# Normed rows of the second RMSNorm in natural column order, the permutation into quarters made by their stores

**Profiler page.** How to read it: one execution, slowest core, us unless ns; L and a number is a source line. 1 busy time by engine, 2 the same in 40 slices (tenths; PEclk the granted TensorE clock), 3 DMA queues, 4 the chain that set the end, 5 groups by cost and what they waited for, 6 DMA issues and landing times.

```text
span 1903.6 us, 31250 instructions
## 1 busy us (share of the span) xinstructions
PE 1822.6 (96%) x11336; PEld 1625.5 (85%) x11336; DVE 1486.2 (78%) x2317; ACT 1052.3 (55%) x1493; POOL 458.3 (24%) x417
## 2 busy tenths in 40 slices
PE   6999999998999999999979999999999999999996
PEld 6888878887679988767869999999999999999985
DVE  4444788999777677988777888888888888888887
ACT  4334337896761433388435566555666665555564
POOL 1000002222850100044232233332223333322221
PEclk9999999999999989999989999999999999999998
DMA  6323230000033422301446877777777777777876
GB/s 215 106 100 127 95 116 1 2 1 23 29 110 119 189 98 85 115 1 40 149 190 211 275 257 262 253 256 253 261 265 268 260 258 255 257 248 260 320 257 246
DMA packets 63780, 325.15 MB, mean 171 GB/s; under 512 B 9360, under 2 KB 15632, under 8 KB 33488
## 3 DMA queue, kind: packets, MB, share of 16 engines
q1 hardware_dynamic: 46640, 265.55, 39.7%
q0 software_dynamic: 17056, 58.47, 9.9%
HBM read 287.55 MB, written 34.87 MB: 169 GB/s over the span
## 4 chain that ended last, share of the span: by engine, by line
PE 82%; DVE 11%; ACT 4%; issue 3%; DMA 1%; SPq 0%; POOL 0%; POOLq 0%; DVEq 0%; ACTq 0%
PE psum L2657 21%; PE psum L2183 11%; PE psum L2185 10%; PE psum L2184 10%; PE psum L2658 9%; PE psum L2403 3%; PE psum L2676 3%; PE psum L2677 3%; PE psum L2366 2%; PE psum L2367 2%; PE psum L2384 2%; DVE wlo L1392 1%; PE psum L2514 1%; PE psum L2615 1%; DVE conv_acc L1581 1%
## 5 line engine op out<-in xcount | busy, mean ns | idle before, releaser
L2657 PE MATMUL psum<-xT,whi 128*128 128x384 f32 x1024 | 296.5, 361 | 4.0 <-DVE ye_p L2160 3.2
L2657 PE MATMUL psum<-xT,whi_x 128*128 128x384 f32 x1024 | 293.7, 359 | 0.0
L2658 PE MATMUL psum<-xT,wlo 128*128 128x192 f32 x1024 | 257.6, 252 | 0.0
L2658 PE MATMUL psum<-xT,wlo_x 128*128 128x192 f32 x1024 | 256.4, 250 | 0.0
L2085 DVE TENSOR_TENSOR wlo_x<-wraw_x,whi_x 128x2048 fp32r<-128x2048 f32 x96 | 219.6, 2287 | 45.0 <-ACT whi_x L1332 44.6
L2183 PE MATMUL psum<-ht_hi,whi 128*128 128x512 f32 (+1 forms) x624 | 237.6, 381 | 10.7 <-DVE ht_lo L1414 6.6
L2085 DVE TENSOR_TENSOR wlo<-wraw,whi 128x2048 fp32r<-128x2048 f32 x94 | 214.9, 2286 | 27.6 <-ACT whi L1332 27.6
L2185 PE MATMUL psum<-ht_hi,wlo 128*128 128x512 f32 (+1 forms) x624 | 235.1, 377 | 0.0
L2184 PE MATMUL psum<-ht_lo,whi 128*128 128x512 f32 (+1 forms) x624 | 235.0, 377 | 0.0
L2657 PEld LDWEIGHTS psum<-xT,whi 128*128 128x128 f32 x1024 | 194.0, 189 | 5.8 <-issue 5.0
L2658 PEld LDWEIGHTS psum<-xT,wlo 128*128 128x128 f32 x1024 | 197.2, 193 | 0.5
(11 more groups left out here) (410 smaller groups left out, 4274.0 us busy)
## 6 DMA issues: line engine op xcount, KB each, us to landing
wraw<-moe_chunks SPq DMA_DIRECT2D x96, 1024.0 KB, 5.1
wraw_x<-moe_chunks SPq DMA_DIRECT2D x96, 1024.0 KB, 6.4
wraw<-w_in_chunks SPq DMA_DIRECT2D x36, 1024.0 KB, 4.9
wraw<-w_out_chunks SPq DMA_DIRECT2D x8, 1024.0 KB, 5.5
xin<-x POOLq DMA_DIRECT2D x12, 512.0 KB, 5.3
acc_scratch<-x POOLq DMA_DIRECT2D x12, 512.0 KB, 3.0
h_scratch<-h POOLq DMA_DIRECT2D x12, 512.0 KB, 4.0
fin<-acc_scratch SPq DMA_DIRECT2D x11, 512.0 KB, 6.8
```

The costliest lines, as they stand in the source:

```text
L2657: mm(bank[:, 0:2 * TOK], hi[:, k, cols], xT[:, k, :], start=(k == 0), stop=False)
L2658: last = mm(bank[:, 0:TOK], lo[:, k, cols], xT[:, k, 0:TOK], start=False, stop=(k == KT - 1))
```

**Timings so far.**

| what | value |
|---|---|
| time, median of 3 runs | 1901.31 us (1899.09 to 1901.61) |
| the profiled execution's own time | 1905.39 us |
| span of its profile | 1903.6 us |
| TensorE (PE) busy | 1822.6 us, 96% |
| VectorE (DVE) busy | 1486.2 us, 78% |
| ScalarE (ACT) busy | 1052.3 us, 55% |
| GpSimd (POOL) busy | 458.3 us, 24% |
| DMA packets | 63780, of which 9360 under 512 B |
| queue of GpSimd's transfers (q0) | 17056 packets, 58.47 MB, 9.9% of 16 engines' span |

**Reference program.**

```python
def rmsnorm(x, g):
    xf = x.astype(jnp.float32)
    y = xf * lax.rsqrt(jnp.mean(xf * xf, axis=-1, keepdims=True) + RMS_EPS)
    return (y * g.astype(jnp.float32)).astype(x.dtype)
...
def expert_choice_ffn(x, w_router, w_gate, w_up, w_down):
    b, s, d = x.shape
    t = b * s
    cap = CAPACITY_FACTOR * t // N_EXPERTS
    xf = x.reshape(t, d)
    logits = jnp.einsum('td,de->te', xf, w_router, preferred_element_type=jnp.float32)
    aff = jax.nn.softmax(logits, axis=-1)
    gate, idx = lax.top_k(aff.T, cap)
    xe = xf[idx]
    hid = jax.nn.silu(jnp.einsum('ecd,edf->ecf', xe, w_gate)) * jnp.einsum('ecd,edf->ecf', xe, w_up)
    ye = jnp.einsum('ecf,efd->ecd', hid, w_down) * gate[..., None].astype(x.dtype)
    out = jnp.zeros_like(xf).at[idx.reshape(-1)].add(ye.reshape(-1, d))
    return out.reshape(b, s, d)
...
            h = rmsnorm(x, norm1_g[l])
            x = x + token_mixers(h, w_in[l], lam_qk[l], attn_sub_g[l], conv_w[l], conv_b[l], dt_bias[l],
                                 a_log[l], d_skip[l], ssm_norm_g[l], w_out[l], lam_init)
            h = rmsnorm(x, norm2_g[l])
            x = x + expert_choice_ffn(h, w_router[l], w_gate[l], w_up[l], w_down[l])
        return rmsnorm(x, final_g)
```

**Patch.** VectorE makes a tile's normed rows with one operation over 1024 columns in their natural order. The router's weights stay as they are loaded, so their permutation and its semaphore go. The store of a tile's normed rows becomes four DMAs, one for each quarter: each takes 8 pieces of 32 columns (128 bytes) from each of the 128 rows and writes them side by side in HBM. `h_scratch` holds the same as before. The semaphore of a row buffer now counts 80 for a tile (five DMAs) where it counted 32 (two).

```diff
--- before.py
+++ after.py
@@ -225,7 +225,6 @@
         gcur_p = at("gcur_p", o + 2.85, [64, 1])
         si_s = at("si_s", o + 3.0, [P, 1], U32)
         si_p = at("si_p", o + 3.05, [64, 1], U32)
-        router2 = at("router2", S0 + 2, [P, KT, NE])
         pmark2 = at("pmark2", o + 3.3, [1, 8])
         fi_p = at("fi_p", o + 3.45, [64, 1], U32)
         w_dt = at("w_dt", o + 3.6, [P, KT, 32], F32R)
@@ -311,7 +310,7 @@
         idx_ready, cur_ready = sem("idx_ready"), sem("cur_ready")
         xs_in, xp_in = sem("xs_in"), sem("xp_in")
         x_turned, xhi_done, xlo_done = sem("x_turned"), sem("xhi_done"), sem("xlo_done")
-        router_done, quarters_done = sem("router_done"), sem("quarters_done")
+        quarters_done = sem("quarters_done")
         tile_done, red_done, silu_done, hm_done = sem("tile_done"), sem("red_done"), sem("silu_done"), sem("hm_done")
         hhi_done, hlo_done = sem("hhi_done"), sem("hlo_done")
         ys_done, tp_done, yp_done = sem("ys_done"), sem("tp_done"), sem("yp_done")
@@ -624,14 +623,6 @@
             load_tile(0)
             load_tile(1)
             pool.dma_start(gain[:, :], gains[0]).then_inc(gain_in, 16)
-            pool.wait_ge(fixed_in, 32)
-            for q in range(4):
-                for b_ in range(4):
-                    own.step(pool.tensor_copy(
-                        router2[32 * b_:32 * b_ + 32, 2 * q:2 * q + 2, :],
-                        p_("router")[32 * q:32 * q + 32, :].rearrange("p (h k n) -> p h k n", h=2, k=4)[:, :, b_, :]))
-            own.wait()
-            pool.tensor_copy(p_("router"), router2[:, :, :].rearrange("p k n -> p (k n)")).then_inc(router_done, 1)
             for s, (t0, nt, blocks, cap) in enumerate(SEQS):
                 ph = 7 * s
                 L = nt * P
@@ -802,14 +793,18 @@
                     t = t0 + j
                     pool.wait_ge(h2_done, t + 1)
                     if t >= 4:
-                        pool.wait_ge(rows_out[t % 4], 32 * (t // 4))
+                        pool.wait_ge(rows_out[t % 4], 80 * (t // 4))
                     pool.dma_start(acc_dram[t * P:(t + 1) * P, :], x2[:, j, :]).then_inc(rows_out[t % 4], 16)
-                    pool.dma_start(h2_dram[t * P:(t + 1) * P, :], h2[:, t % 4, :]).then_inc(rows_out[t % 4], 16)
+                    for q in range(4):
+                        pool.dma_start(
+                            h2_dram[t * P:(t + 1) * P, 256 * q:256 * q + 256].rearrange("r (k c) -> r k c", c=32),
+                            h2[:, t % 4, :].rearrange("p (k q c) -> p k q c", q=4, c=32)[:, :, q, :]
+                            ).then_inc(rows_out[t % 4], 16)
                 if s == 0:
                     load_tile(10)
                     load_tile(11)
                 for i in range(4):
-                    pool.wait_ge(rows_out[i], 32 * (t0 + nt) // 4)
+                    pool.wait_ge(rows_out[i], 80 * (t0 + nt) // 4)
                 pool.memset(mark[0:1, 0:1], 0.0).then_inc(phase_pool, 1)
                 if s:
 
@@ -1572,8 +1567,6 @@
                             dve.wait_ge(col_out, NM * b + i + 1)
                             if i == 1:
                                 dve.wait_ge(h_turned, 2 * (t0 + nt))
-                            if 8 * s + i == 0:
-                                dve.wait_ge(router_done, 1)
                             if 8 * s + i >= 2:
                                 dve.wait_ge(conv_act, 8 * s + i - 1)
                             own.link(ts(acc[:, 0:L], xbc[:, i, 0:L], p_("conv_w", 5 * i), None, ALU.mult))
@@ -1924,16 +1917,10 @@
                         dve.wait_ge(rms2_done, t + 1)
                         own.link(dve.reciprocal(small[:, 3, j:j + 1], small[:, 2, j:j + 1]))
                         if t >= 4:
-                            dve.wait_ge(rows_out[t % 4], 32 * (t // 4))
+                            dve.wait_ge(rows_out[t % 4], 80 * (t // 4))
                             dve.wait_ge(h2_turned, 2 * (t - 3))
-                        for q in range(4):
-
-                            def of_quarter(ap):
-                                return ap.rearrange("p (k q c) -> p k q c", q=4, c=32)[:, :, q, :]
-
-                            ins = stt(out=h2[:, t % 4, 256 * q:256 * q + 256].rearrange("p (k c) -> p k c", c=32),
-                                      in0=of_quarter(x2[:, j, :]), scalar=small[:, 3, j:j + 1],
-                                      in1=of_quarter(gain2[:, :]), op0=ALU.mult, op1=ALU.mult)
+                        ins = stt(out=h2[:, t % 4, :], in0=x2[:, j, :], scalar=small[:, 3, j:j + 1], in1=gain2[:, :],
+                                  op0=ALU.mult, op1=ALU.mult)
                         ins.then_inc(h2_done, 1)
                     if i < nt:
                         dve.wait_ge(ss2_done, t0 + i + 1)
@@ -2608,8 +2595,6 @@
                         keep_busy(pb[5][:, BLK // 2:BLK], 1)
                     if i >= 3:
                         j = i - 3
-                        if t0 + j == 0:
-                            pe.wait_ge(router_done, 1)
                         pe.wait_ge(h2T_out, 2 * (t0 + j) + 2)
                         for k in range(KT):
                             last = mm(pb[4][:, j * NE:(j + 1) * NE], h2T[:, (t0 + j) % 2, k, :],
```

**Estimate beforehand.** At the output projection's end TensorE was taken as busy, fed by VectorE, with small-piece stores ending both stages late: plus 40 us and plus 30 us, less about 2 us of VectorE gain, gave 1968 us, range 1918 to 2045.

**Outcome.** Change in run time: +0.2%.

The changed kernel takes 1904.7 us (median of 20 runs, 1902.97 to 1909.2) against 1901.55 us (20 runs, 1898.0 to 1906.32): the ratio is 1.002, 95% interval 1.0014 to 1.0027, so about 3.2 us slower, 2.7 to 5.1 us by the interval. The forecast was 1968 us.

What follows compares the result with a forecast made beforehand.

Steps and rivals of the forecast that it cites:

- 40 us for the sample's stage: End of the eight-tile stage: piecewise stores end near 722 us, delaying the next stage's first transfer from 682: plus 40 us.
- 30 for the prompt's: End of the four-tile stage: stores end near 1009 us, where the mark stood at 977: plus 30 us.
- 2 us that VectorE gains: Normed rows: one operation replaces four, 0.5 to 0.7 us a tile, counted for three of twelve tiles, about 2 us.
- the price of a piece on the 16 engines: Normed-row stores: 128 B pieces estimated at 40 ns each, 2.6 us a store, 10 us a tile.
- The strongest counter-case: Both stage ends: under 12 ns a piece, stores fit the tile's time; about 1899 us; faster by over 0.2% given 0.05.

**Why the prediction was wrong.**

**Its direction was right and its size far off.** It said that the stores in small pieces would end both stages late and cost about 68 us, 40 us for the sample's stage and 30 for the prompt's less 2 us that VectorE gains, and the kernel is 3.2 us slower. The main cause is the tail of the prompt's stage, four tiles, from the first normed tile to the router's phase: GpSimd issues the piecewise stores for 16.45 us, its mark comes 3.9 us after the last of them, and VectorE, ready before, waits 4.92 us for it. The tail was 18.5 to 18.7 us in two profiles of the kernel before and is 22.2 us. With the prompt's rows alone stored whole it was 17.3 us; with four stores a tile kept, but in 1 KB pieces, 17.3 us too, and that kernel took 0.9991 of the time before (0.9982 to 0.9999). So the pieces of 128 B cost 4.9 us there, the tail without them is 1.2 to 1.4 us shorter than before, and the difference of 3.5 to 3.7 us lies within the 2.7 to 5.1 us measured. Part of the 1.2 to 1.4 is the clock's, as said below.

**The sample's stage feels the stores a little.** Nothing of the size of the 40 us is there. But with the sample's rows in 128 B pieces VectorE waited for GpSimd's mark at the end of that stage in all five kernels, 0.99 us in the changed one and 0.17 to 2.85 in the other four, and in neither profile of the kernel before nor with 1 KB pieces. From the first normed tile to the router's phase these five took 41.6 to 41.9 us, the kernel before 41.9 and 39.9, the one with 1 KB pieces 40.4: the wait was shortest, 0.17 us, in the one of the five whose TensorE clock had stood low the longest (a mean of 0.83 from 660 to 700 us). With the prompt's rows alone stored whole the kernel took 2.8 us more (0.8 to 3.9) than with 1 KB pieces in both stages, though the prompt's tails are equal, which a cost of the sample's stores would explain. The changed kernel, though, took 5.3 us more than the one with 1 KB pieces, of which the prompt's tail is 4.9, and that leaves about half a microsecond for it. So what the sample's stage costs, between nothing and 3 us, stays open; no run changed its stores alone.

**The step that failed is the price of a piece on the 16 engines.** It was read as 56 ns and then taken as 40 ns, from two loads of 1 KB pieces, one of 1024 pieces (5.6 us to landing) and one of 512 (3.8 us). But the larger load also moved 512 KB more. A plain 512 KB store kept the 16 engines for 1.3 us in the kernel before (the queue had 51.8% of them over 20 us with eight such stores), so by that price most of the 1.8 us between the two loads was bytes, and the pieces were priced with it. With no large stores beside it, a store of 1024 pieces of 128 B takes 0.55 us of all engines (46.5% of 19 us for 16 stores), which with 64 pieces on each engine is 8.6 ns a piece, and 0.66 us with the large stores between (65.3% of 24 us, less four times 1.3, over 16). The forecast had 2.6 us. Against 0.32 us for the same 128 KB in large pieces it is a factor of 1.7 to 2, not of 8.

**How the pieces travel shows in the packets.** The rows of the window 955 to 982 us, first before, then after:

```profile
DMA packets 1187, 4.49 MB, mean 166 GB/s; under 512 B 128, under 2 KB 128, under 8 KB 1152
```

```profile
DMA packets 1365, 4.38 MB, mean 162 GB/s; under 512 B 320, under 2 KB 320, under 8 KB 1344
```

Eight DMAs gave 128 small packets before and twenty gave 320 after, 16 for each DMA. What is left under 8 KB is 1024 packets in both (1152 less 128, 1344 less 320), for the same eight times 512 KB: 4 KB each, whether the pieces are of 4 KB or of 128 B, so by the counts 32 small pieces share a packet. That this is why a piece is cheap is likely but not shown. The Trainium skill's page "DMA: Bandwidth & Descriptors", section "SWDGE vs HWDGE vs iDMA", gives a packet as preferably at most 4096 B and at most 64 descriptors; the 4 KB and 32 pieces counted here lie within both. The same page, under "Specifications", wants 512 B or more in a transfer for line rate; the trace agrees in direction, with 1.7 times the engine time at 128 B against 4 KB.

**The term that was left out is GpSimd's issue.** The strongest counter-case said that under 12 ns a piece both ends would stay where they were and the kernel would be faster. A piece took 8.6 ns of the engines and the kernel is slower all the same, so the direction came out right by luck, through a term that the prediction had put at nothing without a reason. Its condition was too wide by its own sum, too: at 12 ns a tile needs 4.4 us of the engines, and the prompt's tiles came 2.2 to 3.9 us apart in the kernel before. A store of 1024 pieces keeps GpSimd for 0.885 us and one of 128 pieces for 0.53, so a tile takes 4.07 us to issue where it took 1.06, while the prompt's tiles are normed 3.5, 3.0 and 2.4 us apart (starts at 958.22, 961.68, 964.70 and 967.06 us). Its last store was issued at 976.25 us, 7.9 us after the last rows were ready. The sample's tiles come up to 5.5 us apart, and there GpSimd catches up between them, which is why the same stores are mostly hidden. The price could have been read before. The two loads from which the price of a piece was taken show it too, in the kernel before:

```profile
L787 POOL DMA_DIRECT2D x<-x x2: 797/866/934, 552.8 to 917.9; - x2
```

They kept GpSimd for 0.80 and 0.93 us, where a transfer in 128 pieces kept it for 0.53.

**Issue and engines share the limit.** That issue alone sets the end was my first theory, and it fell: with the four 512 KB stores of the tiles themselves, 2.2 us of it, moved to SyncE, first store to mark stayed at 20.4 us and the wait for the last landing grew from 3.9 to 6.4 us. With the large stores taken out of the stretch altogether the mark came 4.0 us sooner, and the last landing 2.1 us behind the last issue. With each piecewise store doubled it was again issue that ended last, 12.2 us later. So in the changed kernel the engines are 1.8 us behind an issue that is itself too slow: without their backlog, by an estimate from these numbers, the mark would still come 18.6 us after the first store (16.45 of issue and 2.1 to land), and VectorE is ready at 15.6. How the engines come to need longer with both kinds of store than their packet times add up to (15.7 us of 24) stays open.

**VectorE's gain was right in kind and somewhat too large.** Forecast were 0.5 to 0.7 us a tile and 2 us in all; an operation of 1.29 us replaced 1.67 us, 0.38 us a tile, and with 1 KB pieces the kernel took 1.3 us less than before (0.2 to 3.4 by its interval). In the prompt's tail VectorE was ready 17.2 us after the first tile where it had needed 18.4 to 18.6. Not all of this is the operation: in the last 3 us before that point the granted clock was 0.72 and 0.77 in the two profiles of before and 1.00 in the changed kernel. In two variants with the single operation, the one with every piecewise store of the prompt doubled and the one with the large stores taken out, it was 0.71 and 0.70, and VectorE was ready at 18.0. So 0.4 to 0.6 us are the operation's and the rest is the clock's.

**What to carry to other kernels.**

Work that leaves a busy engine for a DMA has two prices, the issuing engine's time, which grows with the number of pieces, and the DMA engines' time, and both have to fit between two tiles at the end of a stage, where nothing is left to hide them. Read the price of a small piece from transfers of equal bytes, or take the bytes out first, and read the issuing engine's own time from the same rows. And compare a stage between two fixed instructions of its own, since in one and the same kernel the spans of two profiles differed by 5.8 us and a distance across a change of phase by 4.7. Look at the granted clock inside the stage even then, and test a measure of one stage against the time of many runs: here the tail alone gave 4.9 us where the time gave 2.5 to 2.9.

**What the runs showed of the hardware that was not expected.**

A store of 1024 pieces of 128 B, on GpSimd's queue, takes 0.885 us to issue and 0.55 us of the 16 engines; 128 pieces take 0.53 us to issue. A tile of 512 KB in such pieces is thus 2.2 us of the engines with nothing beside it (2.6 us with the large stores between), against 1.3 us in 4 KB pieces.

The TensorE clock falls to 1.2 GHz for some microseconds around the change from the sample's to the prompt's stage in every profile (granted clock 0.50 from 668 to 672 us in the first profile of the kernel before, with TensorE on the router's matmuls of 16 columns just before). For how long differs from run to run: a mean of 0.83, 0.87 or 0.91 over the same 40 us, with 330.9, 328.0 or 326.2 us from stage to stage. Whether it falls before the end of the prompt's tail differs too, and moves VectorE's end there by 0.8 us.
